# State-space running sums with both parts in one 32-row buffer, and weight chunks split in signalled pieces

## The edit

The running sums, and what leads to them, are computed in 32 rows, rows 16 to 31 a copy of rows 0 to 15 (the weight columns, dt_bias and a_log are given twice). c_parts holds the upper part in rows 0 to 15 and the lower part in rows 16 to 31, so one selecting matmul of 32 rows (with r_head) or one spreading matmul (with r_pair) takes both parts. POOL goes through a chunk piece by piece: it casts piece 0, then casts piece j and subtracts piece j-1, and signals each cast and each subtraction. The output projections of GLA, MLA, retention and stick-breaking attention, and the SSD stage's second chunk, wait for the piece that holds their next two tiles, where they waited for the whole chunk; all other users wait for the whole chunk as before. The SSD stage's second chunk fills its two banks tile by tile together, where it filled one after the other.

```diff
@@ -63,11 +63,13 @@
     t = np.arange(T)
     ssd = {"reset128": np.repeat((t % 128 != 0).astype(f)[None], P, 0),
            "reset64": np.repeat((t % 64 != 0).astype(f)[None], P, 0)}
-    pair_of = np.zeros((P, 8 * P), f)
-    for h in range(SSD_HEADS):
-        pair_of[h, 64 * h:64 * h + 64] = 1.0
+    pair_of, head_of = np.zeros((P, 8 * P), f), np.zeros((P, SSD_HEADS), f)
+    for part in range(2):
+        for h in range(SSD_HEADS):
+            pair_of[16 * part + h, 64 * h:64 * h + 64] = 1.0
+            head_of[16 * part + h, h] = 1.0
     fixed = {"ssd_ident": np.eye(P, dtype=f), "ssd_mask": np.where(r[:, None] <= r[None, :], 0.0, -1e30).astype(f),
-             "ssd_pair": pair_of}
+             "ssd_pair": pair_of, "ssd_head": head_of}
     pos = np.arange(T, dtype=f)
     inv = (f(1.0) / (f(10000.0) ** (np.arange(0, 32, 2, dtype=f) / f(32)))).astype(f)
     ang = (pos[None, :] * inv[:, None]).astype(f)
@@ -145,8 +147,7 @@
     for name in layers:
         if name == "ssd":
             w = i["w_in_even"][0]
-            pad = np.zeros((D, 16), np.float32)
-            add(cols_of(w[:, 2560:2576], pad, w[:, 5648:5664]))
+            add(cols_of(w[:, 2560:2576], w[:, 2560:2576], w[:, 5648:5664]))
             add(w[:, 2048:2304])
             add(w[:, 2304:2560])
             for u in range(8):
@@ -254,8 +255,9 @@
     p["norm_ffn3"] = tiles(i["ffn_norm_2"][1])
     p["conv_w"] = i["conv_w"][0].reshape(4, 12, P).transpose(2, 1, 0).reshape(P, 48)
     p["conv_b"] = tiles(i["conv_b"][0])
-    p["dt_bias"] = pad(i["dt_bias"][0])
-    p["a_log"] = pad(i["a_log"][0])
+    p["dt_bias"] = twice(i["dt_bias"][0])
+    p["a_log"] = twice(i["a_log"][0])
+    p["low_part"] = np.where(np.arange(P) < 16, 0.0, -1.0).astype(np.float32)[:, None]
     p["d_skip"] = tiles(np.repeat(i["d_skip"][0], 64))
     p["ssd_norm"] = tiles(i["ssd_norm"][0])
     p["gk_b"] = tiles(i["gla_gk_b"][0])
@@ -333,8 +335,9 @@
         s_ones = sem("ones_set")
         s_x = [sem(f"x_tile_{k}_loaded") for k in range(KD)]
         s_raw = [sem("chunk_loaded_even"), sem("chunk_loaded_odd")]
-        s_hi = sem("chunk_hi_done")
+        s_hi = [sem(f"chunk_part_{j}_rounded") for j in range(4)]
         s_begun = sem("chunk_split_begun")
+        s_part = [sem(f"chunk_part_{j}_split") for j in range(3)]
         s_split = sem("chunk_split")
         s_used = sem("chunk_used")
         s_sq = sem("square_ready")
@@ -416,9 +419,14 @@
             return product(pe, out_ap, [(*weight(slot, kb, ncols, k, c0, n, base), hi[:, k0 + k, :], lo[:, k0 + k, :])
                                         for k in tiles], ready, tiles[0] > 0, tiles[-1] == kb - 1)
 
-        def features2(pe, banks, slot, ready, hi=h_hi, lo=h_lo, tiles=range(KD)):
+        def part_split(c, k):
+            return (s_part[k // 2], c + 1) if k < 6 else (s_split, c + 3)
+
+        def features2(pe, banks, slot, ready, hi=h_hi, lo=h_lo, tiles=range(KD), split=None):
 
             for k in tiles:
+                if split is not None and k % 2 == 0:
+                    pe.wait_ge(*part_split(split, k))
                 pe.wait_ge(*ready[k])
                 for half, bank in enumerate(banks):
                     wh, wl = weight(slot, KD, 256, k, half * P, P)
@@ -498,14 +506,15 @@
         head_e = take(2 * T, e=2)
         b_t = [xdt.rearrange("p t n -> p (t n)"), xdte.rearrange("p t n -> p (t n)")]
         d_raw, d_t1, d_t2 = head_e[:, 0, :], head_e[:, 1, :], head_ea
-        c_hi, c_lo = a_hi[0:16, 8, :], a_lo[0:16, 8, :]
-        r_ident, r_mask, r_pair = a_hi[:, 9, 0:P], a_hi[:, 10, :], a_lo[:, 9:11, :].rearrange("p k n -> p (k n)")
+        c_hi, c_parts = a_hi[0:32, 8, :], a_lo[0:32, 8, :]
+        r_ident, r_mask, r_head = a_hi[:, 9, 0:P], a_hi[:, 10, :], a_hi[0:32, 9, P:P + SSD_HEADS]
+        r_pair = a_lo[0:32, 9:11, :].rearrange("p k n -> p (k n)")
 
         s_dt2, s_cum, s_dtT, s_tok, s_last = (sem("ssd_dt_log"), sem("ssd_cum_split"), sem("ssd_dt_turned"),
                                               sem("ssd_dt_tokens"), sem("ssd_last_sum"))
         s_te1 = sem("ssd_to_end_log")
         s_fixed, s_ready = sem("ssd_fixed_loaded"), sem("ssd_fixed_rounded")
-        fixed = scr[:, cm_at:cm_at + 10 * P]
+        fixed = scr[:, cm_at:cm_at + phase_len["ssd_fixed"]]
         s_gl, s_dts, s_bcp, s_bs = (sem("ssd_gained_split"), sem("ssd_dt_scaled"), sem("ssd_first_tile_product"),
                                     sem("ssd_b_scaled"))
         s_px, s_c1, s_conv, s_convo = (sem("ssd_x_product"), sem("ssd_conv_begun"), sem("ssd_conv_summed"),
@@ -678,6 +687,12 @@
         @block.gpsimd
         def _(pool):
             pool.sem_inc(s_split, 2)
+
+            def low(c, slot, parts, j):
+                pool.wait_ge(s_hi[j], c + 1)
+                pool.tensor_tensor(w_lo[:, slot, parts[j]], raw[:, slot, parts[j]], w_hi[:, slot, parts[j]].bitcast(F32),
+                                   ALU.subtract).then_inc(s_split if j == len(parts) - 1 else s_part[j], 1)
+
             for at, n_pairs, pair in chunk_runs(layers):
                 with pool.Fori(at, at + n_pairs) as i:
                     for slot, width in enumerate(pair):
@@ -685,14 +700,15 @@
                         pool.wait_ge(s_raw[slot], 16 * i + 16)
                         pool.wait_ge(s_used, 2 * i + slot + 1)
                         pool.sem_inc(s_begun, 1)
-                        for piece in pieces(width):
-                            ins = pool.tensor_copy(w_hi[:, slot, piece], raw[:, slot, piece])
-                        ins.then_inc(s_hi, 1)
-                        pool.wait_ge(s_hi, 2 * i + slot + 1)
-                        for piece in pieces(width):
-                            ins = pool.tensor_tensor(w_lo[:, slot, piece], raw[:, slot, piece],
-                                                     w_hi[:, slot, piece].bitcast(F32), ALU.subtract)
-                        ins.then_inc(s_split, 1)
+                        parts = pieces(width)
+                        for j, piece in enumerate(parts):
+                            pool.tensor_copy(w_hi[:, slot, piece], raw[:, slot, piece]).then_inc(s_hi[j], 1)
+                            if j:
+                                low(2 * i + slot, slot, parts, j - 1)
+                        low(2 * i + slot, slot, parts, len(parts) - 1)
+                        for j in range(len(parts), 4):
+                            pool.sem_inc(s_hi[j], 1)
+                            pool.sem_inc(s_part[j - 1], 1)
 
 
         @block.tensor
@@ -749,9 +765,7 @@
 
                 c0, mix = first_chunk[name] + STAGE_CHUNKS[name] - 4 + c, mix_before[name] + 8
                 bank = residual_bank(name, c)
-                if tiles[0] == 0:
-                    chunk_split(c0)
-                features2(pe, (bank, bank + 1), c0 % 2, {k: (s_mix, mix - 7 + k) for k in tiles}, a_hi, a_lo, tiles)
+                features2(pe, (bank, bank + 1), c0 % 2, {k: (s_mix, mix - 7 + k) for k in tiles}, a_hi, a_lo, tiles, c0)
 
             def residual(name, c0, r, mix):
                 left = left_tiles(name)
@@ -760,11 +774,10 @@
                 for c in range(4):
                     begun = left.get(c)
                     if not begun:
-                        chunk_split(c0 + c)
                         pe.wait_ge(s_res, 8 * r + max(2 * c, 2))
                     bank = residual_bank(name, c)
                     features2(pe, (bank, bank + 1), (c0 + c) % 2, ready, a_hi, a_lo,
-                              begun or range(KD)).then_inc(s_used, 1)
+                              begun or range(KD), c0 + c).then_inc(s_used, 1)
 
             def ssd(c0):
                 pe.wait_ge(s_ones, 1)
@@ -780,9 +793,8 @@
                     for i, (a, b) in enumerate(((wh, a_hi[:, k, :]), (wh, a_lo[:, k, :]), (wl, a_hi[:, k, :]))):
                         mm = pe.matmul(ps[0:48, 7, :], a, b, start=(k == 0 and i == 0), stop=(k == KD - 1 and i == 2))
                 mm.then_inc(s_used, 1)
-                chunk_split(c0 + 1)
-                features(pe, ps[:, 2, :], (c0 + 1) % 2, 256, 0, P, hi=a_hi, lo=a_lo).then_inc(s_bcp, 1)
-                features(pe, ps[:, 3, :], (c0 + 1) % 2, 256, P, P, hi=a_hi, lo=a_lo).then_inc(s_used, 1)
+                features2(pe, (2, 3), (c0 + 1) % 2, {k: (s_gl, k + 1) for k in range(KD)}, a_hi, a_lo,
+                          split=c0 + 1).then_inc(s_used, 1)
                 chunk_split(c0 + 2)
                 features(pe, ps[:, 4, :], c0 % 2, 256, 0, P, ready=h_ready("ssd")).then_inc(s_bcp, 1)
 
@@ -851,17 +863,14 @@
                         k = 2 * u + e
                         if u:
                             pe.wait_ge(s_hm, k - 1)
-                        sel = r_ident[0:16, k:k + 1].to_broadcast([16, P])
-                        for i, part in enumerate((c_hi, c_lo)):
-                            pe.matmul(ps[:, 4 + e, :], sel, part, start=(i == 0), stop=False)
```

(38 more changed lines are left out.)

## The program it belongs to

```python
def ssd_gla_layer(h, w_in, ..., w_out):
    proj = h @ w_in
    z, xbc, dt_raw, q, k, v, g, gk_low = jnp.split(proj, _offsets(IN_SIZES), axis=-1)
    y_ssd = ssd_mixer(z, xbc, dt_raw, ...)
    y_gla = gla_mixer(q, k, v, g, gk_low, ...)
    return jnp.concatenate([y_ssd, y_gla], axis=-1) @ w_out

def ssd_mixer(z, xbc, dt_raw, ...):            # 16 heads, chunks of 128 tokens
    xbc = jax.nn.silu(causal_depthwise_conv(xbc, conv_w, conv_b))
    ...
    dt = jax.nn.softplus(dt_raw + dt_bias).reshape(bsz, nc, Q, G, K)
    a = dt * (-jnp.exp(a_log)).reshape(G, K)
    a_cum = jnp.cumsum(a, axis=2)
    seg = a_cum[:, :, :, None] - a_cum[:, :, None, :]
    decay = jnp.exp(jnp.where(causal[:, :, None, None], seg, -jnp.inf))
    ...
    y_off = jnp.einsum('bclgn,bcgkpn,bclgk->bclgkp', cm, prev, jnp.exp(a_cum))
```

## Where the time went without the edit

| | us |
|---|---|
| time, median of 3 (lowest to highest) | 2968.11 (2967.7 to 2969.7) |
| the profiled execution's own time | 2967.51 |
| its span in the trace | 2965.7 |
| PE busy | 2909.3 (98%) |
| PEld busy | 2343.4 (79%) |
| POOL busy | 1846.7 (62%) |
| DVE busy | 1256.3 (42%) |
| ACT busy | 556.7 (19%) |

### Its profile

How to read it: one execution, slowest core, us unless ns; L and a number is a source line. 1 busy time by engine, 2 the same in 40 slices (tenths; PEclk the granted TensorE clock), 3 DMA queues, 4 the chain that set the end, 5 groups by cost and what they waited for, 6 DMA issues and landing times.

```text
span 2965.7 us, 36263 instructions
## 1 busy us (share of the span) xinstructions
PE 2909.3 (98%) x13704; PEld 2343.4 (79%) x13704; DVE 1256.3 (42%) x1457; ACT 556.7 (19%) x779; POOL 1846.7 (62%) x1822
## 2 busy tenths in 40 slices
PE   8999999999998999999999999999999999999998
PEld 5778887888875677888888888888888777788887
DVE  7665325323345564423333324453133455543241
ACT  4442221000123442000011101210001444310000
POOL 5447447777763235767775575677777553577775
PEclk9999999999999999999999999999999999999999
DMA  3112222222220011223232222222322111122222
GB/s 135 57 58 85 71 71 85 84 102 99 86 90 27 32 34 65 99 79 112 81 131 71 73 98 86 71 99 82 110 95 90 68 57 57 57 99 87 105 90 87
DMA packets 38566, 242.28 MB, mean 82 GB/s; under 512 B 4288, under 2 KB 4672, under 8 KB 16592
## 3 DMA queue, kind: packets, MB, share of 16 engines
q1 hardware_dynamic: 37296, 237.19, 22.9%
q10 hardware_dynamic: 1184, 3.89, 0.4%
HBM read 238.97 MB, written 2.10 MB: 81 GB/s over the span
## 4 chain that ended last, share of the span: by engine, by line
PE 93%; DVE 2%; POOL 2%; ACT 1%; DVEq 1%; DMA 1%; issue 0%; ACTq 0%; SPq 0%; POOLq 0%
PE ps L404 65%; PE ps L426 13%; PE ps L1350 1%; PE ps L1319 1%; PE ps L1134 1%; PE ps L1151 1%; PE ps L1161 1%; POOL w_lo L693 1%; PE ps L1277 1%; PE ps L1336 1%; PE ps L1363 1%; PE ps L1267 1%; PE ps L1122 1%; PE ps L1309 0%; DMA raw<-weights 0%
## 5 line engine op out<-in xcount | busy, mean ns | idle before, releaser
L689 POOL CAST w_hi<-raw 128x512 fp32r<-128x512 f32 (+1 forms) x909 | 594.4, 695 | 1081.5 <-PE ps L404 861.4
L693 POOL TENSOR_TENSOR w_lo<-raw,w_hi 128x512 fp32r<-128x512 f32 (+1 forms) x909 | 1252.4, 1407 | 20.2
L404 PE MATMUL ps<-h_hi,w_hi 128*128 128x512 f32 x1904 | 757.2, 398 | 15.5 <-DVE h_lo L1840 9.7
L404 PE MATMUL ps<-h_lo,w_hi 128*128 128x512 f32 x1904 | 744.2, 391 | 0.0
L404 PE MATMUL ps<-h_hi,w_lo 128*128 128x512 f32 x1904 | 744.2, 391 | 0.0
L404 PEld LDWEIGHTS ps<-h_hi,w_hi 128*128 128x128 f32 x1904 | 359.4, 189 | 98.0 <-DVE h_lo L1840 10.5
L404 PEld LDWEIGHTS ps<-h_lo,w_hi 128*128 128x128 f32 x1904 | 359.5, 189 | 76.5 <-issue 4.1
L404 PEld LDWEIGHTS ps<-h_hi,w_lo 128*128 128x128 f32 x1904 | 359.3, 189 | 76.1
L404 PE MATMUL ps<-a_hi,w_hi 128*128 128x512 f32 x832 | 325.9, 392 | 4.5 <-DVE a_lo L1840 1.8
L404 PE MATMUL ps<-a_hi,w_lo 128*128 128x512 f32 x832 | 324.4, 390 | 0.0
L404 PE MATMUL ps<-a_lo,w_hi 128*128 128x512 f32 x832 | 324.3, 390 | 0.0
(11 more groups left out here) (294 smaller groups left out, 3583.7 us busy)
## 6 DMA issues: line engine op xcount, KB each, us to landing
raw<-weights SPq DMA_DIRECT2D x169, 1024.0 KB, 4.8
raw<-weights SPq DMA_DIRECT2D x64, 704.0 KB, 4.0
raw<-weights SPq DMA_DIRECT2D x8, 640.0 KB, 3.8
raw<-weights SPq DMA_DIRECT2D x8, 512.0 KB, 3.6
x<-x_in SPq DMA_DIRECT2D x8, 256.0 KB, 6.2
x_out<-x SPq DMA_DIRECT2D x1, 2048.0 KB, 6.3
scr<-phase_ret ACTq DMA_DIRECT2D x1, 1536.0 KB, 7.4
scr<-phase_mla ACTq DMA_DIRECT2D x1, 640.0 KB, 4.4
```

The costliest lines, as they stand in the source:

```text
L404: mm = pe.matmul(out_ap, a, b, start=(i == 0 and not begun), stop=(i == n - 1 and ended))
L689: ins = pool.tensor_copy(w_hi[:, slot, piece], raw[:, slot, piece])
L693: ins = pool.tensor_tensor(w_lo[:, slot, piece], raw[:, slot, piece], w_hi[:, slot, piece].bitcast(F32), ALU.subtract)
```

## Forecast, written ahead of the run

PE was taken to bound the kernel nearly everywhere; 5.5 us from the SSD stage and 5.5 us net from GLA's output projection made 11 us, 2957 us. Predicted was 2957.5 us, range 2952 to 2964.

## On the chip

Change in run time: -0.42%.

| | before | after |
|---|---|---|
| time, median of 6 | 2968.9 us | 2956.72 us |
| lowest to highest | 2967.7 to 2970.41 us | 2954.72 to 2957.55 us |
| ratio | | 0.9958, 95% interval 0.9946 to 0.997 |
| span of the traced execution | 2965.7 us | 2955.6 us |
| granted clock of the traced execution | 0.992 | 0.992 |

The kernel became 12.2 us faster by the medians, and 10.1 us by the two traces. 2957.5 us had been forecast, with a range of 2952 to 2964 us.

A forecast was written before the change was run, and what follows sets the result against it.

The forecast's parts named there:

- PE bounds the kernel, and nothing takes the removed matmuls back: SSD stage: PE is busy throughout the loop, so removing 24 matmuls at 0.23 us each gains 5.5 us.
- The wait in the GLA output projection goes: GLA output projection: PE's 6.0 us wait for the third chunk ends, as the first piece is ready after 2.7 us.
- The clock comes back with the wait: GLA output projection, third chunk: the wait seems to cost clock too, so up to 2 us more come back.
- Part is given back at the feed-forward layer's first chunk: First feed-forward chunk behind GLA: still waited for whole, POOL ends at 477.6, PE arrives at 476.4, some 1.2 us lost.
- Nothing else moves: Stages other than SSD and GLA: hardly any wait to be ended, so the sum has no gain there.
- the two terms of the sum: 5.5 us from matmuls removed in the SSD stage and 5.5 us net from GLA's output projection.
- The way to a slower kernel, eight signalled steps of POOL for each chunk: All 240 chunks: PE waiting 0.1 us at each would add 24 us, giving 2981 us; 0.03 for slower.

## Looking back

### Why the prediction was right in its sum, and where its terms were off

The kernel went from 2968.9 to 2956.72 us, 12.2 us (10.1 us by the two traces). The main cause is twofold and each half was run by itself: 24 fewer matmuls on TensorE (PE), which is the bottleneck there, gave 5.0 us alone (2.4 to 7.7), and waiting for pieces of a weight chunk in place of whole chunks, with POOL's order that this needs, gave 7.0 us alone (4.2 to 9.5), because a wait of 6.0 us in the output projection of GLA was gone. At that place the traces show 3.7 us net; the rest of the 7.0 us is not assigned to one place. Forecast were 11 us.

1. **PE bounds the kernel, and nothing takes the removed matmuls back: right, within the interval.** With the 32-row sums alone the kernel took 2962.92 us against 2967.96 us (ratio 0.9983, 0.9974 to 0.9992), 5.0 us, where 24 x 0.23 = 5.5 us were forecast. The price was read from a chain of waits, in which two selecting matmuls took 0.66 us and one takes 0.43 us now; the 0.39 to 0.50 us that the table of groups gives for one matmul include the overlap with its neighbours and would have priced the 24 at 9 to 12 us. The Trainium skill, "TensorE: Matmul & The Clock Gate", section "LDWEIGHTS (loading the stationary operand)", says that loading 32 rows takes as long as loading 128, since the columns count; the traces agree, with 0.18 us for a weight load of 16 rows before, 0.18 us for one of 32 rows in the changed kernel, and 0.19 us for one of 128 rows in both.

2. **The wait in the GLA output projection goes: right.** PE waited 6.0 us for the third chunk; in the changed kernel the same chunk has no wait, and its first matmul gained 6.1 us (from 8.2 to 14.3 us earlier than before). With the output projections waiting for whole chunks again, and POOL's piecewise order kept, the wait was 6.1 us again and the kernel took 2962.14 us, 5.4 us more than the changed one. That kernel has POOL's new order and was 0.8 us from the one with the 32-row sums alone, less than the noise of either. The reason is in POOL's timeline: a whole chunk takes it 8.6 us, a first piece 2.4 us (2.7 had been forecast), and PE came 2.5 us after POOL began.

3. **The clock comes back with the wait: right there, but one step too few.** Behind the 6.0 us wait PE had run at half clock (matmuls of 0.63 us), and 1.8 us more were gained behind the third chunk's first matmul (14.3 to 16.1 us), as forecast ("up to 2"). The forecast did not carry this to the wait that it expected next.

4. **Part is given back at the feed-forward layer's first chunk: right in kind, mis-sized.** 1.2 us had been forecast; PE waited 2.2 us, and behind it PE fell to half clock and lost 1.8 us more, 4.0 in all. Two terms were off. The wait was too small by 1.0 us: PE was expected at 476.4 us and POOL done at 477.6 us, in the times of the trace before; in the same times PE came at 475.6 us, as no later piece held it, and POOL was done at 477.8 us. And the clock's price was left out. GLA's net gain was 3.7 us in the trace where 5.5 us were forecast. That the loss was this wait is shown: with that chunk waited for in pieces too, the wait and the half clock behind it were gone, 4.0 us came back there, and the kernel took 2949.71 us.

5. **Nothing else moves (the sum has no term for the clock outside GLA): wrong in the traces.** The forecast took PE to run at full clock in all of the SSD loop, but the row it read covers 120 to 180 us of a loop that runs from about 63 to 200 us. Outside that row the trace before had two stretches of 3.4 us at half clock (the granted clock was 0.83 over 10 us at each), which the trace after had not; matmuls there gained 1.6 us each beyond the 0.7 us for each pair of heads. The trace after had one of its own at 208 us, at the end of the SSD loop, which took 1.6 us back. It stood in all five traces of kernels with POOL's new order and in neither of the two other traces at a granted clock of 0.99, which lack that order. At 239 to 246 us small gaps of PE closed and gave 1.0 us, also in those five alone. At the start of the MLA stage the granted clock over 30 us fell from 0.77 to 0.60, and 5.2 us of gain went away (13.0 to 7.8 us); a second trace of the changed kernel showed the same, and the one with the output projections waiting for whole chunks lost 4.1 us there. In the stick-breaking stage 1.6 us came back. These nearly cancel: the two terms of the sum came to 5.5 and 3.7 us in the trace, 9.2 us, and the whole to 10.1 us. That a sum without the clock came this near is luck, not foresight.

6. **The way to a slower kernel, eight signalled steps of POOL for each chunk: it did not happen.** POOL's busy time went from 1846.7 to 1861.6 us, its idle time ahead of subtractions from 20.2 to 0.1 us, and a chunk took it 8.6 us (442.85 to 451.47) where it had taken 8.5. PE's waits for POOL in the output projections and the feed-forward layers fell from 9.1 to 5.0 us in all, where this way would have added 24 us.

The Trainium skill, "TensorE: Matmul & The Clock Gate", section "What's actually happening", says that the clock gate follows how busy PE has been recently; the trace agrees behind the waits of 6.0 and 2.2 us, with matmuls of 0.63 in place of 0.39 us. The stretches of the SSD stage lie where the profile shows PE busy in 10.00 of 10 us, so no wait of PE stands right ahead of them. What does stand there is a run of matmuls on 16 rows: in the trace before the selecting and spreading ones (12 and 14 matmuls shown in the 3.4 us ahead of each stretch), in the trace after eight small ones that take 3.75 us. That they bring the stretch is not shown: the same matmuls stand elsewhere, and at 212.7 us of the trace before, without one. The two stretches of before were missing in the trace with the pieces alone too, which has all the matmuls of before, so the removal of the 24 matmuls is not what made them go. What set them, and what made the MLA stretch longer, stays open: a usable second trace of the kernel before is missing.

### What to carry to other kernels

Where PE is full, price a removed matmul by the spacing in the chain (0.23 us here), not by its displayed duration (0.39 to 0.50 us), and read the granted clock over the whole stage, not over one stretch of it. Where PE waits for a whole chunk that another engine prepares, let it wait for the piece it needs next, and follow the preparing engine through the chunks behind it: it is now the one that is late, and the next consumer that still waits for a whole chunk stands (2.2 us here) and pays once more in clock (1.8 us) until it too waits in pieces. For changes of this size, put matched instructions of two traces side by side and take the medians for the verdict; a single traced execution was up to 4.5 us off its kernel's median (2958.38 against 2962.92 us with the 32-row sums alone).

### What the runs showed of the hardware

- What the clock costs behind a wait did not follow the wait's length: 6.0 us of waiting was followed by 1.8 us of loss, and 2.2 us of waiting also by 1.8 us.
- The granted clock fell to 0.83 over 10 us in stretches where PE is shown busy throughout, and executions of one kernel differed by up to 9.6 us (2958.19 to 2967.76 us with the sums alone), with the granted clock between 0.991 and 0.994.
- One execution of the unchanged kernel on the one core was granted 0.65 over 700 to 1200 us and 0.75 over 3000 to 3500 us, neither of the two levels (1.0 and 0.5) that every other trace shows, and took 4015.83 us.
- Signals on every piece cost POOL nothing that the trace shows. Its pieces vary: a subtraction of 128x512 took 1.30 us or 1.73 us, a cast 0.6 us or 1.07 us. The Trainium skill, "GPSIMD Engine Reference", section "Key points", says that GpSimd shares its SBUF interfaces with VectorE and that they contend when VectorE has two inputs from SBUF; in the trace after, the longer times at 445 to 456 us fall where VectorE was busy with such operations, and the shorter ones mostly where it was idle or had one of its inputs from PSUM, which no run here tested by itself.
